# Attention probabilities transposed in pieces of 1024 columns through two PSUM banks, with one score buffer

**Profile.** The page is one execution under the profiler, slowest core; times in us unless marked ns, Lnnn a source line. Parts: engine busy times, 40 slices in busy tenths (PEclk is TensorE's granted clock), DMA queues, the critical chain, the costliest instruction groups (busy, mean ns, idle before and its releaser), DMA issues.

```text
span 657.2 us, 8786 instructions; the slowest of 8 cores (650.6 to 657.2 us)
## 1 busy us (share of the span) xinstructions
PE 559.6 (85%) x3139; PEld 479.3 (73%) x3139; DVE 420.3 (64%) x769; ACT 351.4 (53%) x677; POOL 222.9 (34%) x167
## 2 busy tenths in 40 slices
PE   2678997989999799980686987887999999999994
PEld 1456775657788588870475776766999999999993
DVE  6587749635899867998887887835433333333334
ACT  2432425435684958797475776446544444444443
POOL 5662322401001434684691000472122222222221
PEclk9787999879999799996788999998999999999998
DMA  8943432112101244472000000355456555555521
GB/s 219 336 140 97 142 115 65 32 32 65 33 0 65 96 129 149 140 289 64 0 2 0 1 1 1 128 158 175 135 183 188 188 192 192 192 178 179 188 98 64
DMA packets 20572, 76.45 MB, mean 116 GB/s; under 512 B 2288, under 2 KB 2416, under 8 KB 20016
## 3 DMA queue, kind: packets, MB, share of 16 engines
q1 hardware_dynamic: 18656, 69.07, 32.7%
q10 hardware_dynamic: 1872, 6.82, 3.3%
HBM read 74.83 MB, written 1.05 MB: 115 GB/s over the span
## 4 chain that ended last, share of the span: by engine, by line
PE 55%; DVE 19%; ACT 8%; issue 7%; POOL 5%; DMA 4%; SPq 0%; DVEq 0%; ACTq 0%
PE PS L1294 13%; PE PS L1336 12%; PE PS L1283 6%; PE PS L1285 6%; PE PS L1284 6%; DVE TIE L1029 3%; DMA XR<-x_columns 3%; DVE SC L945 2%; PE PS L1475 2%; DMA RAW<-kv_weights 2%; DVE PROBS L1180 1%; PE PS L1451 1%; POOL SC L549 1%; ACT SINK L694 1%; ACT RELU L670 1%
## 5 line engine op out<-in xcount | busy, mean ns | idle before, releaser
L444 POOL TENSOR_TENSOR WS<-RAW,WS 128x1024 fp32r<-128x1024 f32 x38 | 90.9, 2398 | 223.6 <-ACT WS L576 223.2
L1294 PE MATMUL PS<-XN,RAW 128*128 128x256 f32 (+1 forms) x512 | 131.4, 418 | 9.4 <-ACT QF L644 4.8
L1294 PEld LDWEIGHTS PS<-XN,RAW 128*128 128x128 f32 x512 | 103.7, 204 | 33.9 <-ACT QF L644 5.2
L1283 PE MATMUL PS<-HF,WS 128*128 128x256 f32 x352 | 99.9, 284 | 0.0
L1284 PE MATMUL PS<-HF,WS 128*128 128x256 f32 x352 | 99.8, 284 | 0.0
L1285 PE MATMUL PS<-HF,WS 128*128 128x256 f32 x352 | 99.7, 283 | 0.0
L576 ACT ACTIVATE WS<-RAW 128x1024 fp32r<-128x1024 f32 x78 | 81.9, 1052 | 29.0 <-PE PS L1336 29.0
L1250 DVE TENSOR_TENSOR HP<-PS,TS 128x256 f32<-128x256 f32 x22 | 9.3, 425 | 116.2 <-PE PS L1285 116.2
L1283 PEld LDWEIGHTS PS<-HF,WS 128*128 128x128 f32 x352 | 67.8, 193 | 0.8
L1284 PEld LDWEIGHTS PS<-HF,WS 128*128 128x128 f32 x352 | 67.8, 193 | 0.8
L1285 PEld LDWEIGHTS PS<-HF,WS 128*128 128x128 f32 x352 | 67.7, 192 | 0.0
(11 more groups left out here) (275 smaller groups left out, 1194.0 us busy)
## 6 DMA issues: line engine op xcount, KB each, us to landing
RAW<-weights SPq DMA_DIRECT2D x114, 512.0 KB, 3.8
XR<-x_columns ACTq DMA_DIRECT2D x13, 512.0 KB, 4.4
XR<-x_columns SPq DMA_DIRECT2D x3, 512.0 KB, 11.0
M<-distances SPq DMA_DIRECT2D x1, 1536.0 KB, 11.0
XT<-own_columns SPq DMA_DIRECT2D x1, 1280.0 KB, 17.2
ROWS<-own_rows SPq DMA_DIRECT2D x1, 1024.0 KB, 14.6
XO<-own_rows SPq DMA_DIRECT2D x1, 1024.0 KB, 5.0
out<-NY SPq DMA_DIRECT2D x4, 256.0 KB, 2.5
```

Source lines behind the costliest of these rows:

```text
L444: ins = g.tensor_tensor(out=split_of(c, 1), in0=raw_of(c), in1=split_of(c, 0).bitcast(f32), op=ALU.subtract)
L1283: mm(o, wh, src[:, 0, k, 0:n], start=k == 0, stop=False)
L1294: ins = mm(PS[:, bank, 0:n], RAW[:, c % NR, P * k:P * (k + 1)], XN[:, k, 0:n], start=k == 0, stop=k == KD - 1)
```

**Starting point.**

- time, median of 2 runs: 667.26 us (654.75 and 679.77)
- profiled execution, its own time: 659.07 us
- its span, slowest core: 657.2 us
- busy PE / VectorE / ScalarE / GpSimd: 85% / 64% / 53% / 34% of the span
- attention, short units: about 315 to 350 us
- attention, long units: about 350 to 413 us

**Computes.**

```python
score = where(causal, einsum('bqh,bqhs->bqs', w, relu(einsum('bqhd,bsd->bqhs', q_idx, k_idx))), -inf)
_, idx = top_k(score, 256)
att = einsum('bqhd,bqkd->bhqk', q, k[idx]) * 64 ** -0.5 - slopes * (t - idx)
p = softmax(where(idx <= t, att, -inf))
out = einsum('bhqk,bqkd->bqhd', p, v[idx])      # 8 heads, one shared key/value head
```

**Change tried.** A piece is 1024 columns (four key tiles of two units) where it was 512, and takes two PSUM banks; two such buffers use banks 2 to 5. The scores keep one buffer of two banks, so each part's scores are issued after the mask of the part before. PT holds two pieces where it held four of half the size. The products follow their transposes by one piece, where it was two. A pair of short units now has two pieces, one in each step; in the two steps in which long units have begun and short pieces remain, the single piece falls into the second of the two parts.

```diff
-    PIECES = [TILES[2 * p] // 2 for p in range(PAIRS)]
+    PIECES = [TILES[2 * p] // 4 for p in range(PAIRS)]
...
+    def turned(m):
+        return PS[:, 2 + 2 * (m % 2):4 + 2 * (m % 2), :].rearrange("p a n -> p (a n)")
...
-        [PT] = place(("PT", [P, 4, 2, 4 * P], f32r))
+        [PT] = place(("PT", [P, 2, 2, 8 * P], f32r))
...
-                        if m >= 4:
-                            act.wait_ge(pt_used, m - 3)
-                        a.activation(PT[:, m % 4, 0, :], PS[:, 4 + m % 2, :], ACT.Copy).then_inc(pt_hi, 1)
-                        if v in (0, None) and m == pieces[0] and 3 <= i <= len(UNITS):
+                        if m >= 2:
+                            act.wait_ge(pt_used, m - 1)
+                        a.activation(PT[:, m % 2, 0, :], turned(m), ACT.Copy).then_inc(pt_hi, 1)
+                        if m == next(n for _, some_pieces in woven(i) for n in some_pieces) and 3 <= i <= len(UNITS):
                             exponentials(i - 1, 1)
...
-                                               in0=PS[:, 2 * (r % 2):2 * (r % 2) + 2, :].rearrange("p a n -> p (a n)"),
+                                               in0=PS[:, 0:2, :].rearrange("p a n -> p (a n)"),
...
-                        v.tensor_tensor(out=PT[:, m % 4, 1, :], in0=PS[:, 4 + m % 2, :], in1=PT[:, m % 4, 0, :].bitcast(f32),
+                        v.tensor_tensor(out=PT[:, m % 2, 1, :], in0=turned(m), in1=PT[:, m % 2, 0, :].bitcast(f32),
...
-                for a in range(2):
-                    kt = 2 * (m - PIECE_BASE[p]) + a
+                for a in range(4):
+                    kt = 4 * (m - PIECE_BASE[p]) + a
                     for e in range(2):
-                        at = P * (2 * a + e)
-                        ins = nc.tensor.transpose(PS[:, 4 + m % 2, at:at + P], PROBS[(2 * p + e) % 4][:, P * kt:P * (kt + 1)], ident[:, :])
+                        at = P * (2 * (a % 2) + e)
+                        ins = nc.tensor.transpose(PS[:, 2 + 2 * (m % 2) + a // 2, at:at + P], PROBS[(2 * p + e) % 4][:, P * kt:P * (kt + 1)], ident[:, :])
...
-                        if r >= 2:
-                            pe.wait_ge(s_masked, r - 1)
+                        if r >= 1:
+                            pe.wait_ge(s_masked, r)
...
                     for m in pieces:
                         transposes(m)
-                        values(m - 2)
-            for m in range(PIECE_BASE[-1] - 2, PIECE_BASE[-1]):
-                values(m)
+                        values(m - 1)
+            values(PIECE_BASE[-1] - 1)
```

More of the change, by code:

```diff
@@ L1487, in values @@
                 pe.wait_ge(pt_lo, m + 1)
-                for a in range(2):
-                    kt, cols = 2 * (m - PIECE_BASE[p]) + a, slice(OWN * a, OWN * (a + 1))
+                for a in range(4):
+                    kt, cols = 4 * (m - PIECE_BASE[p]) + a, slice(OWN * a, OWN * (a + 1))
                     if kt == 0:
-                        mm(o, VV[:, kt, :], PT[:, m % 4, 0, cols], start=True, stop=False)
-                    ins = mm(o[0:DH, :], VV[:, kt, 0:DH], PT[:, m % 4, 1, cols], start=False, stop=False)
+                        mm(o, VV[:, kt, :], PT[:, m % 2, 0, cols], start=True, stop=False)
+                    ins = mm(o[0:DH, :], VV[:, kt, 0:DH], PT[:, m % 2, 1, cols], start=False, stop=False)
                     if kt:
-                        ins = mm(o, VV[:, kt, :], PT[:, m % 4, 0, cols], start=False, stop=kt == TILES[2 * p] - 1)
+                        ins = mm(o, VV[:, kt, :], PT[:, m % 2, 0, cols], start=False, stop=kt == TILES[2 * p] - 1)
                 ins.then_inc(pt_used, 1)
@@ L1514, in _ @@
                         for a in range(2):
-                            o, cols = PS[:, 2 * (r % 2) + a, :], slice(1024 * part + 512 * a, 1024 * part + 512 * (a + 1))
+                            o, cols = PS[:, a, :], slice(1024 * part + 512 * a, 1024 * part + 512 * (a + 1))
                             mm(o, lhs, KH[:, cols], start=True, stop=False)
```

**Forecast.** It took a serial relay across VectorE, ScalarE and TensorE as the bound, with GpSimd's second-mask chain another floor in the first eight units. Turn +5, short units +1, long units +1 less 0.5 gave +6.5 us: 664 us predicted, range 655 to 677.

**Effect.** Run time went up by 2.1%.

The ratio of the changed kernel to the kernel before is 1.021, with a 95% interval of 1.0137 to 1.0283. The medians are 685.06 us (667.92 to 721.69, 11 runs) against 672.32 us (654.75 to 679.77, 10 runs). The interval reaches to both sides of 2%: that the kernel is slower is clear, that it is slower by over 2% is not. In many executions the cores of a die ran at a lower granted clock, for either kernel; the ratio, and the stage times in this document, are of executions and cores that were not disturbed in that way. The profiled execution took 667.8 us, with a span of 666.0 us on its slowest core, against 659.07 and 657.2.

A forecast was written before the change was run, and what follows sets the result against it.

The forecast's parts named there:

- The base of the sum: The kernel-before times of 654.75 to 659.07 us, to which the forecast added its +6.5 us.
- The turn: Change from short to long units: the single piece falls behind the second part's scores; about 5 us more over two steps.
- TensorE's hop: TensorE's stretch of the relay: eight transposes before the copy, and four score matmuls of 0.23 us waiting for the mask before.
- The short units: First eight units: they lose perhaps 2 us, of which 1.3 us of slack hide most; +1 us.
- the 1.3 us in which VectorE waited for GpSimd's chain: First eight units: VectorE's wait for GpSimd's second-mask chain, taken as slack hiding most of a 2 us loss.
- The long units: Pairs of long units: about 13.7 us for 13.4, so +1 us over three pairs; the last pair loses 0.5 us.
- The other way seen: ScalarE and VectorE bound the relay: 24 pieces save 7 us less the turn's 5, ending at 655; no separate chance given.

**Why the direction was right and the size and range were wrong.**

The slowdown has two causes of about one size: the single score buffer (7.3 to 7.8 us), and the order of work at the turn (6 us), the steps in which the first two long units are begun and the last short pieces remain. The larger pieces gave back about 1.2. Together these are the 12.5 us that the attention lost on the slowest core.

With the single score buffer alone, on the old small pieces, the short units took 39.2 to 39.8 us (34.6 before, 39.2 after the whole change), the turn 11.9 to 12.3 (10.4 before) and the long units 53.0 (52.0 before). With the larger pieces as well, the long units took 52.0 again, and that is most of what these gave back. The place of the one short piece in each of two steps cost 6 us: with that piece put back into the first of the two parts, and everything else as changed, the turn fell from 18.3 to 18.8 us to 11.9 to 12.4. The larger piece with two score buffers was not run.

- **The forecast** was +6.5 us, 661 to 666 us, slower but inside 2% as the likeliest case. The ratio measured 1.021 (1.0137 to 1.0283), and the attention lost 12.5 us. The direction held. The size was half of what came. The base of the sum was off too: it stood on 654.75 to 659.07 us, although one of the two times at hand was 679.77, and the kernel before came to a median of 672.32. That is why the range of 655 to 677 us does not hold the median of 685.06: 12.5 us on the base of the sum would have stayed inside it, at 667 to 672.
- **The turn, forecast at +5 us, measured +8.0.** The mechanism was the one predicted: the piece behind the second part's scores, these behind the first mask, the exponentials behind the piece's copy. Its parts were seen apart: with ScalarE's exponentials put ahead of the copy the turn was 16.0 us; with half of the score products left out, 16.3 to 16.6. The mis-sized term is TensorE's hop, its stretch of the file between one engine and the next. I priced four score matmuls at 0.23 us each, from a stretch of the old trace where the granted clock was 1.0. In the turn they took 2.09 us in the first step and 1.85 in the second, not 0.93, and the eight transposes 1.52 and 1.72, where they take 0.89 at the full clock: TensorE, busy 11.2 of the 18.25 us, was at 1.2 GHz in these hops. On a core that ran such a step at the full clock, scores and transposes took 2.08 us together (the first matmul behind a wait 0.50), so the lower clock is 3.0 us of the two steps. The old trace said so too: its mean clock over the turn was 0.83, and four of its score matmuls there (354.21 to 355.48) started 0.42 to 0.43 us apart.
- **The short units, forecast at +1 us, measured +4.5.** The step that failed is that the 1.3 us in which VectorE waited for GpSimd's chain would hide most of the loss. That wait did vanish, but I had taken the two engines' operations as fixed in length. VectorE's rank scan and GpSimd's second operation hold each other up, and in each run the one that started later was the longer for it. Waits for scores of 0.35 and 2.28 us, and one of 1.42 for the piece's copy, brought VectorE to the scan 2.1 us late. It then ended 13.54 us after GpSimd's chain began and not 9.91. With the scan put ahead of that piece's subtraction, it took 4.42 us again, GpSimd's operation 9.6, and the short units 36.5 us. So 2.6 of the 4.5 us are this change of turns. The other 1.9 were not separated; a small subtraction that takes 0.29 us alone and 2.29 to 2.40 beside GpSimd is among them, but when it was moved away, with the scan left late, only 0.3 to 0.5 us were won.
- **The long units, forecast at +1 us and -0.5 for the last pair, measured 0.0.** A pair took 13.52 us for 13.39, where 13.7 was forecast, and the last one 0.3 us less. The durations of the larger pieces were priced well (a copy of 1024 columns 1026 ns against an estimate of 1.05 us, a subtraction 1222 ns against 1.2). The zero is two effects that cancel: with the single score buffer alone this stage took 53.0 us, and the larger pieces brought it back to 52.0. ScalarE did 2 us less work in it. The other way seen, by which the larger pieces save 7 us, came to about 1.2.

**What to carry to other kernels.**

When pieces are made larger, count them at the seams: where one piece is left for two slots, the rounding decides whether it stands beside the critical wait or behind it, and each engine's in-order queue makes everything after it late (6 us here). A buffer given up for a larger tile has a price of its own, which a run with the buffer alone taken away shows: 7.3 to 7.8 us here, against 1.2 that the larger pieces saved. Price TensorE's part of a serial relay at the clock granted in that stretch, not in the dense stretch beside it. Slack against an engine whose operations lengthen one's own was not a reserve here: VectorE came 2.1 us late, GpSimd's operation had started first, and the scan took 5.99 us where it had taken 4.42.

**What was not expected of the hardware.**

Where VectorE's scan and GpSimd's operation ran at once, not both were longer; the order of their starts decided. With the scan 0.06 us ahead, GpSimd's operation took 9.60 us and the scan 4.42. With GpSimd 0.75, 1.04 and 2.0 us ahead, in three kernels, its operation took 5.44 us and the scan 7.23, 6.95 and 5.99, ending each time 2.55 us after GpSimd's. The Trainium skill, in "SBUF — State Buffer", Who interferes with whom, says that a VectorE instruction with two SBUF inputs contends with a GpSimd instruction that reads SBUF, that the port pair they share is an exclusive lock, and that issue order decides who blocks. The small subtraction, of two SBUF inputs, ended 0.15 us after GpSimd's operation and agrees. The scan, of two SBUF inputs too, agrees as to who wins, but it ended 2.55 us after GpSimd's operation and not its own 4.42 later, so some 1.9 us of it ran beside that operation, or GpSimd gave the ports up before the end recorded for it; the runs do not tell which.

The granted clock in the turn was not the same on all cores of one execution: with the exponentials put ahead of the copy, the turn took 16.0 us on core 0 at a mean clock of 0.68, and 14.1 on core 6 at 0.88, whose score matmuls in the second step took 0.23 us where those of core 0 took 0.43.
